# Five buffers for gathered rows instead of six, and a fourth place for the sample's pages and weights

## The chip, the core and the metric

The kernel runs on one core of a Trainium2 chip. The metric is device time in microseconds (us); the profiler's span of one execution, from its first to its last instruction, is a little shorter than that execution's own time. TensorE is called PE, VectorE DVE, ScalarE ACT, GpSimd POOL, and the engine that only issues transfers SP (SyncE).

## What is computed

The reference is one decoder layer for a prompt of 256 tokens and for 8 samples of one token each with a past of 2048 tokens. Attention (selected pages, a window, compressed blocks) and a delta-rule branch are mixed and projected with `w_out`; then an expert layer follows. The part that matters here is the expert layer and the sample's pages:

```python
q = (hb @ w_q).reshape(PEER_BLOCK, PEER_HEADS, 2, PEER_QDIM // 2)
s = einsum('nhpd,pkd->nhpk', q, sub_keys)              # two half keys per head
...                                                    # top 16 of each half, top 16 of the sums: eid, gate
act = gelu(einsum('nd,nhkd->nhk', hb, u_tab[eid]))     # 8 heads x 16 experts = 128 rows of u per token
out = einsum('nhk,nhkd->nd', gate * act, v_tab[eid])   # the same 128 rows of v
```

Each token reads 128 rows of `peer_u` and 128 rows of `peer_v`, 2048 floats each. The samples also read their selected K and V pages from a paged cache by `page_table`, a window of 512 rows, and then `w_out` and `peer_wq` once more for their own eight rows.

## The kernel before

**The gathers.** `ENTRIES` (L1946) lists 528 gathers in one fixed order: for prompt tile 0 128 gathers of `u` rows and 128 of `v` rows, the same for prompt tile 1, then 8 and 8 for the samples (tile NT). One gather brings 128 rows of 8 KB, that is 1,048,576 bytes, into one buffer of the tile `ring`. `pool_gather` (L2579) issues them on POOL's queue at L2606. Gather e goes into `rbuf[e % NBUF]`, and before it POOL waits until the row buffer is used again (L2593): for a `u` row the semaphore `dot`, for a `v` row `v_used`. A `u` gather holds expert h of all 128 tokens, so that one DVE instruction (L2098, called "a dot" below) multiplies and sums it. A `v` gather holds the 128 expert rows of one token, and PE sums them with four matmuls (L2528, "a token"). `NBUF` is 6: `ring[:, 0]`, `ring[:, 1]` and `ring[:, 2]`, two halves each.

**What runs beside the gathers.** In the stage of `u` of tile 0 (PE: `pe_cmp`) the samples' compressed pages are loaded and multiplied. In the stage of `v` of tile 0 PE does `pe_rest` (L2248) between its tokens: the output projection and the expert queries of tile 1, with weights that SP loads into four places (`rest_slot`). In the stage of `u` of tile 1 PE does `pe_samp` (L1604), the samples' scores against 20 items of K (4 of the window, 16 of pages); DVE does steps of `dve_samp` after the numbers of dots in `SAMP_DOTS` (L2213). In the stage of `v` of tile 1 PE does `pe_samp_values` (L1675, 20 items of V) and `pe_samp_rest` (L1722, 32 blocks of `w_out` and `peer_wq`, the "third weight pass") after the tokens in `SAMP_AT` (L2536).

**The sample's places.** Each of these 40 + 32 items is 1 MB. Item i goes into `half_slot[i % 3]` (L1359): the two halves of `ring[:, 3]` and a place in `pT`. `half_free` (L1366) lets item i go when item i - 3 is used (`item_used`, which PE raises). Window items and weight blocks are one transfer of SP. A paged item is eight transfers of 128 KB, four by SP (`sp_samp`, L1385) and four by ACT, which puts them behind its own moves: in `act_samp` (L1542) after every fourth K tile, in `act_samp_values` (L1564) after certain value tiles. SP goes through its list in order and waits at the first item whose place isn't free.

**Fixed pauses of the gathers' users.** DVE starts the first dot only after the eight heads of `dve_queries`; PE does the first step of `pe_rest` and the first block of the expert queries without a token between; the first dot of tile 1 waits for `whole` on ACT and `dve_add` on DVE; POOL makes the samples' constants (`pool_samp_late`, L1409) ahead of gather ("u", 1, 24).

Of the kernel before, what the change touches and what calls it, by code (L numbers as in the profile page):

```python
# [89 lines left out]
def layer_program(nc, io, outs):  # L90
    ctx = ExitStack()
    with ctx:
# [95 lines left out]
        def bank(i):  # L188
            return ps[:, i, :]
# [1166 lines left out]
        wq_full = lambda h: (items_before(2) + 32, items_before(3) + 32, 0)[h % 3] + 16 * (h // 3 + 1)  # L1356


        half_slot = [ring[:, 3, 0:D], ring[:, 3, D:2 * D], third_slot]  # L1359
        half_in = [sem(f"half_in{j}") for j in range(3)]  # L1360
        N_HALVES, N_THIRD = 40, 2 * KD
        paged = lambda i: 4 <= i < 20 or 24 <= i < N_HALVES
        half_count = lambda i: sum(128 if paged(k) else 16 for k in range(i % 3, i + 1, 3))
        ACT_PAGES = (1, 3, 5, 7)

        def half_free(eng, i):  # L1366

            if i >= 3:
                eng.wait_ge(sem("item_used"), i - 2)

        def page_of(i, pp):
            if i < 20:
# [4 lines left out]
        def load_pages(eng, i, pages):  # L1377
            half_free(eng, i)
            for pp in pages:
                page = eng.value_load(pagesb[0:1, page_of(i, pp):page_of(i, pp) + 1], min_val=0, max_val=NPHYS - 1)  # L1380
                eng.dma_start(half_slot[i % 3][:, pp * 256:(pp + 1) * 256],
                              io["cache_sel_kv"][0, bass.ds(page, 1), :, 0 if i < 20 else 1].rearrange("a t h d -> (a t) (h d)")
                              ).then_inc(half_in[i % 3], 16)

        def sp_samp(sp):  # L1385
            win = io["state_win_kv"][0].rearrange("b (t p) s h d -> p (b t) s (h d)", p=P)
            sp.wait_ge(sem("rest_used"), 2 * KD)
            sp.wait_ge(sem("keyscore_mm"), 2 * HEADS)
            for i in range(N_HALVES):
                if paged(i):  # L1390
                    load_pages(sp, i, [pp for pp in range(8) if pp not in ACT_PAGES])
                else:
                    half_free(sp, i)
                    sp.dma_start(half_slot[i % 3].rearrange("p (a c) -> p a c", c=256),
                                 win[:, 8 * (i % 20):8 * (i % 20) + 8, 0 if i < 20 else 1]).then_inc(half_in[i % 3], 16)
            for k in range(N_THIRD):
                i = N_HALVES + k
                half_free(sp, i)
                sp.dma_start(half_slot[i % 3], io["w_out" if k < KD else "peer_wq"][0, (k % KD) * P:(k % KD + 1) * P, :]).then_inc(half_in[i % 3], 16)

        def pool_samp(pool):
            c = sem("samp_consts")
# [128 lines left out]
        def act_samp(act):  # L1531
            act.wait_ge(sem("rest_used"), 2 * KD)
            act.wait_ge(sem("keyscore_mm"), 2 * HEADS)
            for n in range(80):
                if n == SCMP_TURN:
                    act.wait_ge(sem("samp_top"), 1)
                    act.activation(scmp, scmp, ACT.Exp, bias=stop_[:, 0:1], accum_out=stotal[:, 0:1]).then_inc(sem("samp_exp"), 1)
                act.wait_ge(sem("kt_T"), n + 1)
                if n >= 4:
                    act.wait_ge(sem("kt_used"), n - 3)  # L1540
                act.activation(KT[:, n % 4, :], bank(5 + n % 2), ACT.Copy).then_inc(sem("kt_moved"), 1)  # L1541
                i = n // 4 + 3  # L1542
                if n % 4 == 3 and i < 20 and paged(i):
                    load_pages(act, i, ACT_PAGES)
            act.wait_ge(sem("samp_top"), 2)
            act.activation(swin, swin, ACT.Exp, bias=stop_[:, 2:3], accum_out=stotal[:, 2:3]).then_inc(sem("samp_exp"), 1)
            act.activation(ssel, ssel, ACT.Exp, bias=stop_[:, 1:2], accum_out=stotal[:, 1:2]).then_inc(sem("samp_exp"), 1)
            for i in range(2):
                act.wait_ge(sem("samp_pT"), i + 1)
                act.activation(PTs3[:, 8 * i:8 * i + 8, 0:ROWS], v3(bank(5 + i), 0, 8, ROWS), ACT.Copy).then_inc(sem("samp_pt_act"), 1)  # L1550
            act.wait_ge(sem("samp_pT"), 3)
            act.activation(PTw3[:, :, 0:ROWS], v3(bank(7), 0, 4, ROWS), ACT.Copy).then_inc(sem("samp_pt_act"), 1)
            act.activation(PTc, bank(7)[0:NC, 256:320], ACT.Copy).then_inc(sem("samp_pt_act"), 1)
            act.wait_ge(sem("vnew_mm"), 1)
            for i in range(2):
                act.activation(vnew[i], bank(4)[0:ROWS, 128 * i:128 * i + 128], ACT.Copy).then_inc(sem("vnew_moved"), 1)

        def act_samp_values(act):
            for n in range(2 * NB):
                act.wait_ge(sem("pv_mm"), n + 1)  # L1560
                if n >= NB + 2:
                    act.wait_ge(sem("pv_used"), n - NB - 1)
                act.activation(pvw[:, 2 * n:2 * n + 2, :] if n < NB else pvs[n % 2], v3(bank(2 + n % 2), 0, 2, P), ACT.Copy).then_inc(sem("pv_moved"), 1)
                for i in ((24 + (n - 3) // 2,) if n in (3, 5, 7) else (2 * n + 11, 2 * n + 12) if n >= NB else ()):  # L1564
                    if i < N_HALVES:
                        load_pages(act, i, ACT_PAGES)
                yield
# [29 lines left out]
            act_exp(act, NT)  # L1597

        def half_here(pe, i):
            pe.wait_ge(half_in[i % 3], half_count(i))  # L1600

        SCMP_TURN = 12

        def pe_samp(pe):  # L1604
# [20 lines left out]
            def turn(n):  # L1625
                i, col_, p = where(n)
                if n % 4 == 0:
                    half_here(pe, i)
                if n >= 2:
                    pe.wait_ge(sem("kt_moved"), n - 1)  # L1630
                for k in range(4):
                    mm = pe.transpose(bank(5 + n % 2)[:, k * P:(k + 1) * P], half_slot[i % 3][:, col_(k):col_(k) + P], ident[:])  # L1632
                mm.then_inc(sem("kt_T"), 1)
                if n % 4 == 3:
                    pe.wait_ge(sem("kt_T"), n + 1)
                    pe.sem_inc(sem("item_used"), 1)
# [38 lines left out]
        def pe_samp_values(pe):  # L1675
# [8 lines left out]
            def values(n):  # L1684
                b, sel_ = n % NB, n >= NB
                if n >= 2:
                    pe.wait_ge(sem("pv_moved"), n - 1)
                count = PAGES if sel_ else 4
                for k in range(count):
                    i = 24 + 2 * b + k // 8 if sel_ else 20 + b // 2  # L1690
                    if k % 8 == 0:
                        half_here(pe, i)
                    g, at_k = k % 4, k % 8 if sel_ else 4 * (b % 2) + k
                    mm = pe.matmul(bank(2 + n % 2)[32 * g:32 * g + 32, 0:256], (PTs3 if sel_ else PTw3)[:, k, 8 * b:8 * b + 32],  # L1694
                                   half_slot[i % 3][:, at_k * 256:(at_k + 1) * 256], start=k < 4, stop=k >= count - 4)
                    if sel_ and k == 7:
                        mm.then_inc(sem("item_used"), 1)
                mm.then_inc(sem("pv_mm"), 1)
                if sel_ or b % 2 == 1:
                    pe.wait_ge(sem("pv_mm"), n + 1)  # L1700
                    pe.sem_inc(sem("item_used"), 1)
# [20 lines left out]
        def pe_samp_rest(pe):  # L1722
            for half_ in range(2):
                pe.wait_ge(sem("h_ready_s" if half_ else "samp_mixed"), 1)
                for k in range(KD):
                    i = N_HALVES + KD * half_ + k
                    half_here(pe, i)
                    for q in range(4):
                        mm = pe.matmul(bank(2)[32 * q:32 * q + 32, :], mix_s[:, 8 * k:8 * k + 32], half_slot[i % 3][:, 512 * q:512 * q + 512],
                                       start=k == 0, stop=k == KD - 1)  # L1730
                    mm.then_inc(sem("item_used"), 1)
                    if k == KD - 1:
                        pe.wait_ge(sem("item_used"), i + 1)
                        pe.sem_inc(sem("third_sum"), 1)
                    yield
# [211 lines left out]
        ENTRIES += [("u", 1, n) for n in range(SLOTS)] + [("v", 1, n) for n in range(P)]  # L1947
        ENTRIES += [("u", NT, h) for h in range(HEADS)] + [("v", NT, h) for h in range(HEADS)]
        E_OF = {x: e for e, x in enumerate(ENTRIES)}
        NBUF = 6  # L1950
        rbuf = [ring[:, j // 2, (j % 2) * D:(j % 2 + 1) * D] for j in range(NBUF)]
        row_in = [sem(f"row_in{j}") for j in range(NBUF)]
        done_of = lambda e: sum(x[0] == ENTRIES[e][0] for x in ENTRIES[:e + 1])
# [775 lines left out]
```

## Time and profile before

| | us |
|---|---|
| median of 3 runs (2736.68 to 2738.39) | 2737.55 |
| the profiled execution, its own time | 2734.72 |
| its span | 2732.9 |
| DVE busy, PE busy, POOL busy in the span | 1094.4, 1915.0, 772.1 |

The profiled execution lies 2.83 us under the median. In the rows below a time is counted from the start of the span. In a row of the timeline the first two numbers are start and length, and the brackets at its end hold the idle time of that engine just before and what ended it. The DMA share is the mean busy share of the core's 16 transfer engines; where they never run dry it reads 1.01 to 1.04, since the records of neighbouring packets overlap a little.

### The profile page before, as it was taken

Reading aid. Unit: us, or ns where it says so; the run is one execution under the profiler, and the core shown is the slowest. Engines: PE = TensorE matmul, PEld = TensorE weight load, DVE = VectorE, ACT = ScalarE, POOL = GpSimd, SP = SyncE. Lnnn points to the kernel's source line nnn. Section 1 sums busy time; section 2 is a strip of 40 time slices with the busy share of each in tenths; the row PEclk is TensorE's granted clock in tenths of the full one; section 3 lists DMA queues with packets and bytes.
Section 4 is the critical chain, followed back from the end, with each engine's and each line's share of the span. In section 5 each row is a group of like instructions: output and inputs, shape, how many; then the busy total and the mean of one; then the engine's idle time right before and its main releaser. Section 6 shows DMA issues by size and latency. Waiting matters only on the chain.

```text
span 2732.9 us, 30493 instructions
## 1 busy us (share of the span) xinstructions
PE 1915.0 (70%) x11817; PEld 1241.5 (45%) x11817; DVE 1094.4 (40%) x1914; ACT 439.2 (16%) x975; POOL 772.1 (28%) x595
## 2 busy tenths in 40 slices
PE   5799999988889962776738897672764216565673
PEld 1477777868758962665636564120221101110120
DVE  2200003415565398766660117118777850000015
ACT  0100000122163211434400111110221000000011
POOL 1000000000000017434462223337846742222224
PEclk9899999989868985877869999766887556677785
DMA  9799996352026689999999999999999999999997
GB/s 386 274 335 326 348 331 212 114 150 97 11 86 193 211 269 412 413 412 411 412 422 410 419 412 417 413 402 393 406 385 410 360 410 404 401 417 421 421 421 323
DMA packets 284429, 920.20 MB, mean 337 GB/s; under 512 B 22382, under 2 KB 158626, under 8 KB 210106
## 3 DMA queue, kind: packets, MB, share of 16 engines
q0 software_dynamic: 78384, 569.78, 51.1%
q1 hardware_dynamic: 177506, 313.16, 32.1%
q10 hardware_dynamic: 28396, 35.35, 3.6%
q8 instruction: 92, 1.51, 0.2%
q14 instruction: 51, 0.42, 0.0%
HBM read 909.57 MB, written 17.21 MB: 339 GB/s over the span
## 4 chain that ended last, share of the span: by engine, by line
DMA 39%; PE 12%; POOL 9%; DVE 9%; issue 3%; ACT 1%; ACTq 0%; DVEq 0%; POOLq 0%; PEldq 0%
DMA sb_ring<-in_peer_v_dram,sb_modT 20%; DMA sb_ring<-in_peer_u_dram,sb_dist 15%; POOL sb_ring L2606 9%; DVE sb_ring L2098 4%; PE ps L2528 3%; DMA sb_ring<-in_cache_sel_kv_dram 2%; PE ps L1851 2%; PE ps L2284 1%; PE ps L2255 1%; DVE sb_work L2030 1%; DMA sb_pT<-in_cache_sel_kv_dram 1%; DVE sb_work L2027 1%; PE ps L1995 1%; PE ps L1694 0%; PE ps L994 0%
## 5 line engine op out<-in xcount | busy, mean ns | idle before, releaser
L2098 DVE SCALAR_TENSOR_TENSOR sb_ring<-sb_ring,sb_pT 128x2048 f32<-128x2048 f32 x264 | 602.9, 2294 | 210.4 <-DMA sb_ring<-in_peer_u_dram,sb_dist 198.0
L2606 POOL DMA_INDIRECT sb_ring<-in_peer_u_dram,sb_dist x256 | 457.6, 1787 | 496.9 <-DVE sb_ring L2098 309.0
L2528 PE MATMUL ps<-sb_ring,sb_xT 128*32 128x512 f32 x2048 | 338.7, 756 | 217.2 <-DMA sb_ring<-in_peer_v_dram,sb_modT 214.4
L2606 POOL DMA_INDIRECT sb_ring<-in_peer_v_dram,sb_modT x256 | 254.8, 995 | 584.8 <-PE ps L2528 560.0
L418 PE MATMUL ps<-sb_hT,sb_ring 128*128 128x264 f32 x1664 | 374.8, 387 | 0.0
L418 PEld LDWEIGHTS ps<-sb_hT,sb_ring 128*128 128x128 f32 x1664 | 314.8, 190 | 66.0 <-issue 13.0
L2528 PEld LDWEIGHTS ps<-sb_ring,sb_xT 128*32 128x32 f32 x2048 | 50.3, 121 | 442.1 <-DMA sb_ring<-in_peer_v_dram,sb_modT 395.3
L2363 PE MATMUL ps<-sb_ident,sb_ring 128*128 128x128 f32 x512 | 103.2, 359 | 135.7 <-DMA sb_ring<-in_cache_cmp_kv_dram 108.6
L1653 PE MATMUL ps<-sb_work,sb_pT 128*64 128x512 f32 x160 | 98.0, 699 | 94.0 <-ACT sb_work L1541 66.0
L2363 PEld LDWEIGHTS ps<-sb_ident,sb_ring 128*128 128x128 f32 x512 | 77.7, 184 | 158.8 <-DMA sb_ring<-in_cache_cmp_kv_dram 127.2
L2417 ACT ACTIVATE sb_pT<-ps 128x256 f32<-128x256 f32 x256 | 127.3, 660 | 98.8 <-PE ps L2363 98.6
L212 PE MATMUL ps<-sb_ring,sb_work 128*32 128x512 f32 x768 | 102.2, 673 | 27.4 <-DMA sb_ring<-in_w_ada_dram 27.0
L877 POOL DMA_DIRECT2D out_conv_p_dram<-sb_work x1 | 0.8, 752 | 421.2 <-DVE sb_work L572 421.2
L495 DVE TENSOR_SCALAR sb_pT<-ps 128x264 f32<-128x264 f32 x32 | 13.9, 433 | 245.4 <-PE ps L418 245.4
L2027 DVE MAX8 sb_work<-sb_work 128x8 f32<-128x128 f32 (+3 forms) x102 | 31.0, 331 | 193.5 <-ACT sb_work L1587 104.4
L1527 DVE COPY sb_params<-ps 128x32 f32<-128x32 f32 x2 | 0.4, 190 | 185.7 <-PEq L1720 185.7
L1541 ACT ACTIVATE sb_work<-ps 128x512 f32<-128x512 f32 x80 | 46.7, 596 | 169.6 <-PE ps L1632 138.8
L2374 PE MATMUL ps<-sb_pT,sb_work 128*128 128x128 f32 x624 | 71.0, 275 | 0.0
L2374 PEld LDWEIGHTS ps<-sb_pT,sb_work 128*128 128x128 f32 x624 | 70.3, 192 | 0.0
L2456 ACT ACTIVATE sb_pT<-ps 32x512 f32<-32x512 f32 x32 | 18.8, 589 | 309.1 <-PEq L2532 300.5
L1653 PEld LDWEIGHTS ps<-sb_work,sb_pT 128*64 128x64 f32 x160 | 17.0, 149 | 112.0 <-ACT sb_work L1541 68.8
L212 PEld LDWEIGHTS ps<-sb_ring,sb_work 128*32 128x32 f32 x768 | 23.6, 118 | 89.3 <-issue 48.5
(575 smaller groups left out, 2428.0 us busy)
## 6 DMA issues: line engine op xcount, KB each, us to landing
sb_ring<-in_w_ada_dram SPq DMA_DIRECT2D x48, 2048.0 KB, 10.8
sb_ring<-in_w_in_dram SPq DMA_DIRECT2D x26, 2048.0 KB, 14.4
sb_ring<-in_w_out_dram SPq DMA_DIRECT2D x19, 1024.0 KB, 10.1
sb_ring<-in_peer_wq_dram SPq DMA_DIRECT2D x18, 1024.0 KB, 14.4
sb_ring<-in_cache_cmp_kv_dram SPq DMA_DIRECT2D x68, 256.0 KB, 12.0
sb_ring<-in_w_out_dram SPq DMA_DIRECT2D x8, 2048.0 KB, 8.4
sb_ring<-in_cache_cmp_kv_dram ACTq DMA_DIRECT2D x60, 256.0 KB, 10.6
sb_pT<-in_peer_wq_dram SPq DMA_DIRECT2D x14, 1024.0 KB, 15.9
```

Of the source, the lines that this page charges most:

```text
L212: mm = pe.matmul(bank(ada_banks(g)[cb])[32 * k:32 * k + 32, :], cT[:, (4 * kq + k) * 32:(4 * kq + k) * 32 + 32], w[:, k, 512 * cb:512 * cb ...
L418: mm = pe.matmul(bank(c)[:, 0:TC], ring[:, slot, k * 256 + c * P:k * 256 + (c + 1) * P], rhs3[:, k, :], start=k == 0, stop=k == KD - 1)
L1541: act.activation(KT[:, n % 4, :], bank(5 + n % 2), ACT.Copy).then_inc(sem("kt_moved"), 1)
L1653: mm = pe.matmul(bank(2 + chunk % 2)[0:ROWS, :], pair_q(p), KT[:, n % 4, :], start=p == 0, stop=p == PAIRS - 1)
L1851: mm = pe.matmul(bank(c)[:, 0:P], ring[:, wo_slot(m), k * 256 + c * P:k * 256 + (c + 1) * P], mix3[:, k, 0:P], start=k == 0, stop=k == KD - 1)
L2027: mark(c, dve.max(out=v[:, lo:lo + 8], in_=s))
L2098: dve.scalar_tensor_tensor(R3(rows), R3(rows), 1.0, h2r[t] if t < NT else R3(h2w), ALU.mult, ALU.mult, accum_out=(dots if t < NT else dots ...
L2363: mm = pe.transpose(bank(n % 2)[:, c * P:(c + 1) * P], cmp_slot[i % RING][:, pp * 512 + c * P:pp * 512 + (c + 1) * P], ident[:])
L2374: mm = pe.matmul(bank(2 + s)[:, 0:P], w1_at[s * CMP + l], XTs[s][:, l, :], start=l == 0, stop=l == CMP - 1)
L2417: mv = act.activation(XTw[s][:, :, 4 * pp:4 * pp + 4, :], bank(n % 2)[:, 256 * s:256 * s + 256].rearrange("p (h n l) -> p h n l", h=KVH, n ...
L2528: mm = pe.matmul(bank(G % 2)[32 * q:32 * q + 32, :], w, rows[:, 512 * q:512 * q + 512], start=j == 0, stop=j == last)
L2606: pool.indirect_dma_start(rbuf[e % NBUF], None, io["peer_u" if kind == "u" else "peer_v"][0], bass.IndirectOffsetOnAxis(index, 0)).then_in ...
```

## The change

`NBUF` becomes 5, so the second half of `ring[:, 2]` holds no gathered rows any more. It becomes the fourth place `half_slot[3]`. The items go round four places in place of three, `half_free` waits for item i - 4, and ACT issues its four pages of each item one item earlier. Nothing else is different: the same gathers, items, dots and matmuls in the same order.

```diff
-        half_slot = [ring[:, 3, 0:D], ring[:, 3, D:2 * D], third_slot]
-        half_in = [sem(f"half_in{j}") for j in range(3)]
+        half_slot = [ring[:, 3, 0:D], ring[:, 3, D:2 * D], third_slot, ring[:, 2, D:2 * D]]
+        half_in = [sem(f"half_in{j}") for j in range(4)]
...
-            if i >= 3:
-                eng.wait_ge(sem("item_used"), i - 2)
+            if i >= 4:
+                eng.wait_ge(sem("item_used"), i - 3)
...
-                i = n // 4 + 3
+                i = n // 4 + 4
                 if n % 4 == 3 and i < 20 and paged(i):
                     load_pages(act, i, ACT_PAGES)
...
-                for i in ((24 + (n - 3) // 2,) if n in (3, 5, 7) else (2 * n + 11, 2 * n + 12) if n >= NB else ()):
+                for i in ((24 + n // 2,) if n in (1, 3, 5, 7) else (2 * n + 12, 2 * n + 13) if n >= NB else ()):
...
-        NBUF = 6
+        NBUF = 5
```

All the other lines of the diff write `% 4` where `% 3` stood.

## Rows read from the trace of the kernel before

**Rows 1.** The page, part 2: DMA share and GB/s in 40 slices.
```profile
DMA  9799996352026689999999999999999999999997
GB/s 386 274 335 326 348 331 212 114 150 97 11 86 193 211 269 412 413 412 411 412 422 410 419 412 417 413 402 393 406 385 410 360 410 404 401 417 421 421 421 323
```

**Rows 2.** Windows: stretch, engines' busy us (instructions), PEclk, DMA share, GB/s.
```profile
1030.00:2710.00 1680.00, 1005.87 (x6228) 526.07 (x6232) 728.67 (x980) 267.38 (x550) 734.84 (x527) 0.75 1.01 409
1760.00:1830.00 70.00, 45.00 (x225) 5.29 (x226) 0.00 (x0) 0.27 (x1) 26.37 (x29) 0.70 1.01 421
```

**Rows 3.** The page, part 4: the chain that ended last, by engine.
```profile
DMA 39%; PE 12%; POOL 9%; DVE 9%; issue 3%; ACT 1%; ACTq 0%; DVEq 0%; POOLq 0%; PEldq 0%
```

**Rows 4.** The page, part 5: dots, and gathers of u as POOL's instructions.
```profile
L2098 DVE SCALAR_TENSOR_TENSOR sb_ring<-sb_ring,sb_pT 128x2048 f32<-128x2048 f32 x264 | 602.9, 2294 | 210.4 <-DMA sb_ring<-in_peer_u_dram,sb_dist 198.0
L2606 POOL DMA_INDIRECT sb_ring<-in_peer_u_dram,sb_dist x256 | 457.6, 1787 | 496.9 <-DVE sb_ring L2098 309.0
```

**Rows 5.** Windows over the seven gaps, columns as in rows 2.
```profile
1017.00:1027.00 10.00, 6.56 (x33) 4.89 (x33) 9.68 (x15) 7.10 (x16) 4.67 (x3) 0.72 0.50 147
1445.00:1454.00 9.00, 9.00 (x77) 6.64 (x80) 0.00 (x0) 0.00 (x0) 1.87 (x2) 0.95 0.90 336
1572.00:1581.00 9.00, 9.00 (x80) 6.50 (x83) 0.00 (x0) 1.19 (x2) 1.88 (x2) 0.99 0.99 373
1838.00:1846.00 8.00, 6.52 (x19) 2.89 (x18) 7.96 (x10) 4.14 (x7) 6.07 (x3) 0.54 0.68 253
1898.00:1904.00 6.00, 0.00 (x0) 0.00 (x0) 5.96 (x6) 0.00 (x0) 5.39 (x3) 0.50 0.77 281
2020.00:2034.00 14.00, 9.91 (x30) 3.81 (x30) 8.44 (x9) 2.39 (x4) 12.53 (x5) 0.76 0.90 303
2172.00:2184.00 12.00, 11.50 (x72) 8.94 (x68) 7.76 (x8) 1.54 (x4) 11.09 (x4) 0.50 0.53 175
```

**Rows 6.** Timeline of POOL: the gather at each of the seven gaps.
```profile
1021.72 2.75 POOL L2606 DMA_INDIRECT sb_ring<-in_peer_u_dram,sb_dist  x1 [24.48 <-DVE sb_ring L2098]
...
1448.65 0.94 POOL L2606 DMA_INDIRECT sb_ring<-in_peer_v_dram,sb_modT  x1 [10.72 <-PE ps L2528]
...
1575.17 0.94 POOL L2606 DMA_INDIRECT sb_ring<-in_peer_v_dram,sb_modT  x1 [9.63 <-PE ps L2528]
...
1839.32 2.75 POOL L2606 DMA_INDIRECT sb_ring<-in_peer_u_dram,sb_dist  x1 [8.51 <-DVE sb_ring L2098]
...
1897.67 2.69 POOL L2606 DMA_INDIRECT sb_ring<-in_peer_u_dram,sb_dist  x1 [0.27 <-POOL sb_pT L1418]
...
2017.17 11.60 POOL L2606 DMA_INDIRECT sb_ring<-in_peer_u_dram,sb_dist  x1 [9.39 <-DVE sb_ring L2098]
...
2168.97 11.60 POOL L2606 DMA_INDIRECT sb_ring<-in_peer_u_dram,sb_dist  x1 [2.23 <-DVE sb_ring L2098]
```

**Rows 7.** Timeline of DVE: first and last of six dots, and the next.
```profile
2166.41 2.28 DVE L2098 SCALAR_TENSOR_TENSOR sb_ring<-sb_ring,sb_pT 128x2048 f32<-128x2048 f32 x1
...
2177.47 2.28 DVE L2098 SCALAR_TENSOR_TENSOR sb_ring<-sb_ring,sb_pT 128x2048 f32<-128x2048 f32 x1
...
2185.01 2.29 DVE L2098 SCALAR_TENSOR_TENSOR sb_ring<-sb_ring,sb_pT 128x2048 f32<-128x2048 f32 x1 [5.25 <-DMA sb_ring<-in_peer_u_dram,sb_dist]
```

**Rows 8.** Timeline of SP's queue: sample items about 1838 and 1898.
```profile
1846.46 0.37 SPq L1394 DMA_DIRECT2D sb_ring<-in_state_win_kv_dram  x1
...
1862.55 3.66 SPq L1381 DMA_DIRECT2D sb_pT<-in_cache_sel_kv_dram  x4
1921.95 3.65 SPq L1381 DMA_DIRECT2D sb_ring<-in_cache_sel_kv_dram  x4
```

**Rows 9.** Timeline, 2172 to 2186: the next item, a PE step, ACT's four pages.
```profile
2173.58 0.37 SPq L1394 DMA_DIRECT2D sb_pT<-in_state_win_kv_dram  x1
2173.61 6.96 PE L1680 MATMUL ps<-sb_work,sb_cvR 64*128 64x4 f32 x32 [0.17 <-PE ps L1694]
...
2184.23 3.55 ACTq L1381 DMA_DIRECT2D sb_ring<-in_cache_sel_kv_dram  x4
```

**Rows 10.** Timeline of PE: the last token.
```profile
2716.75 1.06 PE L2528 MATMUL ps<-sb_ring,sb_levels 128*32 128x512 f32 x8 [0.81 <-DMA sb_ring<-in_peer_v_dram,sb_small]
```

**Rows 11.** The line of the gathers (L2606): time from issue to landing.
```profile
DMA to landing us min/median/max: 5.7/15.6/28.2
```

More of the change, by code:

```diff
@@ L1356, in layer_program @@
         wq_full = lambda h: (items_before(2) + 32, items_before(3) + 32, 0)[h % 3] + 16 * (h // 3 + 1)
-        half_slot = [ring[:, 3, 0:D], ring[:, 3, D:2 * D], third_slot]
-        half_in = [sem(f"half_in{j}") for j in range(3)]
+        half_slot = [ring[:, 3, 0:D], ring[:, 3, D:2 * D], third_slot, ring[:, 2, D:2 * D]]
+        half_in = [sem(f"half_in{j}") for j in range(4)]
         N_HALVES, N_THIRD = 40, 2 * KD
         paged = lambda i: 4 <= i < 20 or 24 <= i < N_HALVES
-        half_count = lambda i: sum(128 if paged(k) else 16 for k in range(i % 3, i + 1, 3))
+        half_count = lambda i: sum(128 if paged(k) else 16 for k in range(i % 4, i + 1, 4))
         ACT_PAGES = (1, 3, 5, 7)
         def half_free(eng, i):
-            if i >= 3:
-                eng.wait_ge(sem("item_used"), i - 2)
+            if i >= 4:
+                eng.wait_ge(sem("item_used"), i - 3)
         def page_of(i, pp):
@@ L1380, in load_pages @@
                 page = eng.value_load(pagesb[0:1, page_of(i, pp):page_of(i, pp) + 1], min_val=0, max_val=NPHYS - 1)
-                eng.dma_start(half_slot[i % 3][:, pp * 256:(pp + 1) * 256],
+                eng.dma_start(half_slot[i % 4][:, pp * 256:(pp + 1) * 256],
                               io["cache_sel_kv"][0, bass.ds(page, 1), :, 0 if i < 20 else 1].rearrange("a t h d -> (a t) (h d)")
-                              ).then_inc(half_in[i % 3], 16)
+                              ).then_inc(half_in[i % 4], 16)
         def sp_samp(sp):
@@ L1393, in sp_samp @@
                     half_free(sp, i)
-                    sp.dma_start(half_slot[i % 3].rearrange("p (a c) -> p a c", c=256),
-                                 win[:, 8 * (i % 20):8 * (i % 20) + 8, 0 if i < 20 else 1]).then_inc(half_in[i % 3], 16)
+                    sp.dma_start(half_slot[i % 4].rearrange("p (a c) -> p a c", c=256),
+                                 win[:, 8 * (i % 20):8 * (i % 20) + 8, 0 if i < 20 else 1]).then_inc(half_in[i % 4], 16)
             for k in range(N_THIRD):
@@ L1398, in sp_samp @@
                 half_free(sp, i)
-                sp.dma_start(half_slot[i % 3], io["w_out" if k < KD else "peer_wq"][0, (k % KD) * P:(k % KD + 1) * P, :]).then_inc(half_in[i % 3], 16)
+                sp.dma_start(half_slot[i % 4], io["w_out" if k < KD else "peer_wq"][0, (k % KD) * P:(k % KD + 1) * P, :]).then_inc(half_in[i % 4], 16)
         def pool_samp(pool):
@@ L1599, in half_here @@
         def half_here(pe, i):
-            pe.wait_ge(half_in[i % 3], half_count(i))
+            pe.wait_ge(half_in[i % 4], half_count(i))
         SCMP_TURN = 12
@@ L1631, in turn @@
                 for k in range(4):
-                    mm = pe.transpose(bank(5 + n % 2)[:, k * P:(k + 1) * P], half_slot[i % 3][:, col_(k):col_(k) + P], ident[:])
+                    mm = pe.transpose(bank(5 + n % 2)[:, k * P:(k + 1) * P], half_slot[i % 4][:, col_(k):col_(k) + P], ident[:])
                 mm.then_inc(sem("kt_T"), 1)
@@ L1694, in values @@
                     mm = pe.matmul(bank(2 + n % 2)[32 * g:32 * g + 32, 0:256], (PTs3 if sel_ else PTw3)[:, k, 8 * b:8 * b + 32],
-                                   half_slot[i % 3][:, at_k * 256:(at_k + 1) * 256], start=k < 4, stop=k >= count - 4)
+                                   half_slot[i % 4][:, at_k * 256:(at_k + 1) * 256], start=k < 4, stop=k >= count - 4)
                     if sel_ and k == 7:
@@ L1728, in pe_samp_rest @@
                     for q in range(4):
-                        mm = pe.matmul(bank(2)[32 * q:32 * q + 32, :], mix_s[:, 8 * k:8 * k + 32], half_slot[i % 3][:, 512 * q:512 * q + 512],
+                        mm = pe.matmul(bank(2)[32 * q:32 * q + 32, :], mix_s[:, 8 * k:8 * k + 32], half_slot[i % 4][:, 512 * q:512 * q + 512],
                                        start=k == 0, stop=k == KD - 1)
```

## The prediction

> **What bounds the kernel now.** I read the page's slices first. From about 1020 us on the transfer engines are busy nearly all the time, at 360 to 422 GB/s [rows 1]; before that they aren't, but there nothing of this change runs. The windows say it closer: from 1030 to 2710 us the mean DMA share is 1.01, and in a stretch with only gathers and tokens the share is 1.01 at 421 GB/s [rows 2]. No compute engine comes near that: PE is busy 1005.87 of those 1680 us, DVE 728.67. The chain that ended last agrees: DMA has 39% of the whole span, three times the next [rows 3]. So the end of this kernel is the bytes divided by the rate, plus every microsecond in which the transfer engines have nothing to do, plus a short tail. The bytes and their packets stay as they are, so I look only for dry time. A gather is 1,048,576 bytes, and at 421 GB/s that is **2.49 us**, the price of one row buffer.
>
> Ten-microsecond windows over 1017 to 2710 us show seven gaps. Dry time is the full share (1.02, or 1.01 beside `v` gathers) less the share, times the length [rows 5]: 5.2 us at 1017, 1.0 at 1445, 0.2 at 1572, 2.7 at 1838, 1.5 at 1898, 1.7 at 2020 and 5.9 at 2172, some 18 us in all. POOL's rows tell why [rows 6]. At the first four its gather had waited 24.48, 10.72, 9.63 and 8.51 us for a user of rows that was doing something else; at the fifth POOL itself made the samples' constants. These five pauses have a length that other work sets. At the last two a gather took 11.60 us, and that is another mechanism (below).
>
> **The change part by part.** *One row buffer less.* When the users pause, the gathers already issued are all that flows, and POOL can issue nothing. With five buffers the flow ends one row sooner, and the pause ends when it ended before. So each of the five fixed gaps should grow by 2.49 us: **12.5 us**. The least is nothing, if a row is still unfinished when the pause ends; the gap at 1572, with 0.2 us dry, is the nearest to that. The most is 2.49 us each. I take the most, since all five show dry time already.
>
> *The two gaps of 11.60 us.* Here six dots run without a gap, from 2166.41 to 2179.75 us, and the gather issued at 2168.97 ends at 2180.57, 0.82 us after them [rows 6, 7]. POOL's instruction gets in only when DVE stops, and DVE stops when it has no row left. With five buffers the run is one dot shorter: the gather comes 2.21 us sooner (six dots took 2177.47 - 2166.41 = 11.06 us from first to last start, 2.21 each) and the flow ends 2.49 us sooner, net 0.28 us each, **0.6 us** for both. The bounds are a gain of 2.2 us each, if the row isn't missed, and a loss of 2.49 us each. The Trainium skill, in SBUF — State Buffer, section "Who interferes with whom", says that DVE and GpSimd share a port pair, that whoever issues first holds it for the whole instruction, and that the other blocks fully. By that rule one dot would hold a gather, not five; the run's length would not matter, both gaps would cost a full row, and the sum would be 4.4 us higher. The trace decides for the run: 11.60 us are five dots and the gather's own time.
>
> *A fourth place for sample items.* It adds no transfer; SP and ACT issue the same ones, and each item goes out one item earlier. What it could do is put a megabyte into a gap. I look there. At 1017, 1445 and 1572 us the sample stage hasn't begun. At 1838 the three places were full long before, and the next item goes at 1846.46, when item 0 is used [rows 8]; with four places the fourth is full long before too, and the next goes at the same event. At 1898 SP had issued an item at 1862.55 and issues the next at 1921.95 [rows 8]: PE is stopped, and a fourth place would be filled in the 1870s, when the engines are busy anyway. At 2172 one item goes at 2173.58 [rows 9] when an item is used; after the change it is the next one, at the same event. So the fourth place only moves a megabyte to an earlier, full stretch: 0 us, bounds -2.49 us for each of the four gaps in the sample's stages and 0.
>
> *ACT's loads.* Four pages are 3.55 us of ACT's queue [rows 9]. In the values they now also come after tile 1, where ACT's next move is queued behind them; but PE then has 6.96 us of other matmuls [rows 9], which hide them. Without that cover they would cost 3.55 us once. The number of blocks stays the same. In the K stage they are at the same moments as before. SP waits with the same list, and nothing else is queued on it but the final outputs. One semaphore moves from the rows to the places; no instruction is added.
>
> *The steady state and the tail.* With no queue, a buffer's round is a dot of 2.29 us, 0.3 us, a gather of up to 2.75 us, and the landing, 4.44 us after the gather's end (2185.01 - 2180.57) [rows 4, 6, 7]: 9.8 us. Five buffers give 5 x 2.49 = 12.4 us for it, so rows still come at the rate of the transfers: 0 us. At the end PE's last token waits for its row [rows 10], and the last gathers are issued early enough with five buffers by the same round: 0 us, at most one row, 2.49 us.
>
> **The sum** is 12.5 + 0.6 = 13.1 us. The profiled execution took 2734.72 us of its own (span 2732.9 and 1.8 us around it), so it becomes 2747.8; the median of the runs is 2.83 us above it, so I say **2750.6 us**.
>
> **The rivals.**
> *No change.* The rows are not missed where the dry time is small (1445, 1572), and the fourth place covers those at 1838 and 1898; then the gap at 1017 and the two runs of dots cost 2.49 + 0.6 = 3.1 us: 2740.6 us. For it: 6 + 3 and 5 + 4 are the same nine megabytes, and two gaps are barely dry. Against it: the sample's places are full and idle at both later gaps [rows 8].
> *Faster.* The sample's megabyte does go out in the two gaps with runs of dots, because PE goes through its items while POOL is shut out, and the run is shorter: 2.49 + 2.21 = 4.7 us less in each, 9.4 us, and the five pauses cost nothing: 2728.2 us. It decides if, in 2172 to 2184, SP issues two items instead of one. For it: that gap is half dry, 0.53 [rows 5]. Against it: the item goes when PE has used one, and PE has its 6.96 us there.
> *Starved gathers.* If the time from issue to landing, 15.6 us in the median [rows 11], were a latency that fewer buffers don't shorten, a round of 15.6 + 2.3 = 17.9 us would give 3.58 us a row with five and 2.98 with six. Over the 128 dots of tile 1 that is 76 us: 2814 us. Against it: six rows of 2.49 us are 14.9 us, so the 15.6 us are a queue, and a queue gets shorter with one row less.
>
> **How the numbers follow.** The forecast gets 0.66; its own range is 2743 us (two barely dry gaps and one more cost nothing) to 2758 us (both runs of dots cost a full row, and so does the tail). No change gets 0.19, faster 0.08, starved 0.07. To leave out no more than two in ten I take in the forecast and the case of no change: 2737 to 2759 us. A measurement of this kernel can tell about 0.2%, 5.5 us, from no change. Slower by more than that: 0.66 + 0.07 = 0.73; within it 0.19; faster 0.08.
>
> **What would show it.** In the changed profile the same seven windows: the first five about 2.5 us drier each, the gathers of 11.60 us about 9.4 us long, the share elsewhere 1.01 or more, four sample items of SP instead of three before the first dot of tile 1. I am wrong if the dry time of the first five gaps stays as it was, if the share falls between the gaps, or if SP issues items inside gaps where it issued none.

## The result, and the profile after

The changed kernel takes **2753.74 us** (median of five executions, 2750.70 to 2756.36) beside 2737.55 us (five, 2736.55 to 2747.03): the ratio is 1.0060, 95% interval 1.0041 to 1.0079. It is slower by 16.2 us; 13.1 us were forecast, and the time lies inside the range. The profiled execution took 2756.36 us, its span is 2754.6. It is the slowest of the five, and the profiled execution of the kernel before was 2.83 us under its median: the two profiles lie 21.6 us apart, the medians 16.2. What is read from the two profiles below adds up to the larger number.

Where did it go? Two long stretches of the gathers' time, first of the kernel before, then of the changed one (columns as in [rows 2]; the last number is GB/s):

```profile
1000.00:1740.00 740.00, 496.30 (x3530) 375.83 (x3530) 392.92 (x671) 177.23 (x390) 299.89 (x222) 0.81 1.01 409
1740.00:2270.00 530.00, 254.90 (x1121) 89.01 (x1125) 323.76 (x312) 66.97 (x120) 309.94 (x181) 0.69 1.00 397
```

```profile
1000.00:1740.00 740.00, 498.76 (x3506) 375.68 (x3506) 390.19 (x654) 174.72 (x387) 281.81 (x219) 0.81 1.00 404
1740.00:2270.00 530.00, 246.10 (x1037) 88.08 (x1033) 324.92 (x315) 68.31 (x123) 253.87 (x175) 0.67 0.98 386
```

In the first stretch the rate falls by 5 GB/s, in 740 us that is 3.7 MB or 8.8 us at 421 GB/s; in the second, where the samples' work runs beside the gathers of tile 1, by 11 GB/s, which is 5.8 MB or 13.8 us; from 2270 to 2700 us it doesn't fall (415 GB/s in both). The rates are whole numbers, so each of the two is good to some 2 us. The loss is 22.6 us, about what lies between the two spans, and three fifths of it sit in those 530 us. The gaps say it closer. Windows over them, as in [rows 5]:

```profile
1008.00:1023.00 15.00, 5.39 (x26) 4.20 (x27) 14.15 (x36) 5.62 (x12) 3.48 (x2) 0.59 0.57 162
1444.00:1456.00 12.00, 12.00 (x73) 8.94 (x72) 0.00 (x0) 0.00 (x0) 1.87 (x2) 0.74 0.48 183
1576.00:1582.00 6.00, 6.00 (x52) 4.39 (x51) 0.00 (x0) 0.60 (x1) 1.41 (x2) 0.96 0.80 281
1845.00:1857.00 12.00, 12.00 (x79) 9.31 (x78) 11.93 (x12) 5.27 (x7) 6.05 (x3) 0.52 0.55 208
1911.00:1923.00 12.00, 0.00 (x0) 0.00 (x0) 8.20 (x7) 0.00 (x0) 10.34 (x8) 0.50 0.69 260
1935.00:1941.00 6.00, 5.85 (x18) 2.29 (x18) 6.00 (x5) 1.19 (x2) 5.39 (x3) 0.72 0.65 231
2040.00:2052.00 12.00, 10.00 (x39) 3.81 (x37) 6.46 (x7) 2.88 (x5) 10.15 (x5) 0.97 0.82 259
2178.00:2190.00 12.00, 0.23 (x2) 0.24 (x3) 11.79 (x16) 2.11 (x4) 8.36 (x4) 0.50 0.76 289
2193.00:2205.00 12.00, 11.26 (x62) 9.39 (x64) 7.77 (x8) 1.20 (x4) 11.09 (x4) 0.50 0.62 205
```

By the prediction's own measure (full share less the share, times the length) they are 6.8, 6.4, 1.3, 5.6, 4.0, 2.2, 2.4, 3.1 and 4.8 us dry, 36.5 in all where the kernel before had 18.2. The first five answer to the first five of [rows 5]; the sixth, at 1935 us, is new; the seventh answers to that at 2020; the last two were one. The 18.3 us between the sums are most of the time lost, but not all: the first gather of the changed profile is issued at 975.14 us, where it was 977.66, so with the 21.7 us between the spans some 24 us are lost from there on, and 6 of them lie in none of the windows.

POOL's timeline at some of them (the first row, the one at 2037.88 and the last answer to [rows 6]):

```profile
1452.97 0.93 POOL L2606 DMA_INDIRECT sb_ring<-in_peer_v_dram,sb_modT  x1 [13.12 <-PE ps L2528]
...
1934.81 2.75 POOL L2606 DMA_INDIRECT sb_ring<-in_peer_u_dram,sb_dist  x1 [5.00 <-DVE sb_ring L2098]
...
2037.88 8.53 POOL L2606 DMA_INDIRECT sb_ring<-in_peer_u_dram,sb_dist  x1 [10.25 <-issue]
...
2180.69 2.75 POOL L2606 DMA_INDIRECT sb_ring<-in_peer_u_dram,sb_dist  x1 [8.87 <-DVE sb_ring L2098]
2183.74 1.91 POOL L2606 DMA_INDIRECT sb_ring<-in_peer_u_dram,sb_dist  x1 [0.30 <-issue]
2185.95 2.00 POOL L2606 DMA_INDIRECT sb_ring<-in_peer_u_dram,sb_dist  x1 [0.30 <-issue]
2188.26 1.70 POOL L2606 DMA_INDIRECT sb_ring<-in_peer_u_dram,sb_dist  x1 [0.30 <-issue]
2192.19 9.39 POOL L2606 DMA_INDIRECT sb_ring<-in_peer_u_dram,sb_dist  x1 [2.23 <-DVE sb_ring L2098]
```

The gathers at 1934.81 and 2180.69 had waited 5.00 and 8.87 us for DVE, which was doing a block for the samples. In the kernel before the same two had waited 4.19 and 8.03 us, and the windows there are hardly dry: six rows covered these pauses, five don't.

```profile
1917.00:1923.00 6.00, 5.85 (x18) 2.22 (x18) 6.00 (x5) 1.19 (x2) 5.32 (x3) 0.72 1.01 422
2155.00:2167.00 12.00, 0.46 (x4) 0.46 (x5) 11.82 (x15) 1.89 (x2) 8.36 (x4) 0.50 1.00 383
```

The rows at 2037.88 and 2192.19 are the gathers that are shut out while DVE works off its rows, 8.53 and 9.39 us where both were 11.60; at the last it is one dot less. SP's queue and the time from issue to landing answer to [rows 8, 9, 11]:

```profile
1720.56 20.75 SPq L1394 DMA_DIRECT2D sb_ring<-in_state_win_kv_dram  x1
...
2197.52 13.62 SPq L1381 DMA_DIRECT2D sb_ring<-in_cache_sel_kv_dram  x8
```

```profile
DMA to landing us min/median/max: 5.6/12.8/23.4
```

The fourth item of the samples is issued at 1720.56, before the first dot of tile 1, and in the last gap one item is issued, at 2197.52 (its row holds the transfers of two items; the second's begin at 2207.47, behind the gap). A row now lands 12.8 us after its issue in the median, 2.8 less than before, about the 2.49 us of one row.

### The profile page after: what moved, and what is told of

Its sections match the earlier page's. It is cut to its first block, busy times and chain, and to the rows that moved or that the text cites. A ratio compares the mean times of both kernels' runs of the same rounds, so it can differ in the third digit from the quotient of the medians.

```text
span 2754.6 us, 30493 instructions
## 1 busy us (share of the span) xinstructions
PE 1924.9 (70%) x11817; PEld 1241.9 (45%) x11817; DVE 1095.4 (40%) x1914; ACT 438.3 (16%) x975; POOL 706.3 (26%) x595
## 4 chain that ended last, share of the span: by engine, by line
DMA 39%; PE 13%; DVE 9%; POOL 7%; issue 3%; ACT 1%; ACTq 0%; DVEq 0%; POOLq 0%; PEldq 0%
DMA sb_ring<-in_peer_v_dram,sb_modT 20%; DMA sb_ring<-in_peer_u_dram,sb_dist 17%; POOL sb_ring L2606 7%; DVE sb_ring L2098 4%; PE ps L2528 4%; PE ps L1851 2%; PE ps L2284 1%; DMA sb_ring<-in_cache_sel_kv_dram 1%; PE ps L2255 1%; DVE sb_work L2030 1%; DVE sb_work L2027 1%; PE ps L1995 1%; PE ps L1694 0%; PE ps L994 0%; PE ps L1178 0%
## 5 line engine op out<-in xcount | busy, mean ns | idle before, releaser
L2606 POOL DMA_INDIRECT sb_ring<-in_peer_u_dram,sb_dist x256 | 394.9, 1542 | 580.0 <-DVE sb_ring L2098 400.7
L2528 PE MATMUL ps<-sb_ring,sb_xT 128*32 128x512 f32 x2048 | 348.9, 772 | 237.8 <-DMA sb_ring<-in_peer_v_dram,sb_modT 235.0
L2606 POOL DMA_INDIRECT sb_ring<-in_peer_v_dram,sb_modT x256 | 251.8, 983 | 592.5 <-PE ps L2528 572.9
L495 DVE TENSOR_SCALAR sb_pT<-ps 128x264 f32<-128x264 f32 x32 | 13.8, 432 | 245.8 <-PE ps L418 245.8
```

What stands on the lines that cost most here:

```text
L2528: mm = pe.matmul(bank(G % 2)[32 * q:32 * q + 32, :], w, rows[:, 512 * q:512 * q + 512], start=j == 0, stop=j == last)
L2606: pool.indirect_dma_start(rbuf[e % NBUF], None, io["peer_u" if kind == "u" else "peer_v"][0], bass.IndirectOffsetOnAxis(index, 0)).then_in ...
```

## Experiments

**Theory A:** each row buffer less takes 2.49 us of cover from every pause in the issue of gathers, and the place for sample items is worth nothing. Twelve kernels; each ratio is against executions of the kernel before on the same chip.

| kernel | median us | ratio to before, 95% interval |
|---|---|---|
| five rows, three places | 2753.82 | 1.0065 (1.0048 to 1.0081) |
| six rows, two places | 2753.88 | 1.0063 (1.0042 to 1.0085) |
| four rows, four places | 2800.04 | 1.0242 (1.0219 to 1.0266) |
| before, two pauses cut | 2733.96 | 0.9989 (0.9974 to 1.0003) |
| after, two pauses cut | 2748.84 | 1.0037 (1.0024 to 1.0049) |
| after, dots wait for gathers | 2751.89 | 1.0053 (1.0035 to 1.0070) |
| before, three pauses cut | 2730.79 | 0.9981 (0.9969 to 0.9993) |
| after, sample blocks split | 2746.32 | 1.0040 (1.0024 to 1.0056) |
| before, sample blocks split | 2732.60 | 0.9984 (0.9969 to 0.9998) |
| before, split and early dots | 2727.76 | 0.9974 (0.9960 to 0.9989) |
| after, all pauses cut | 2741.96 | 1.0020 (1.0008 to 1.0033) |
| before, split, early dots, waits | 2745.43 | 1.0036 (1.0020 to 1.0052) |

### The two halves of the change

Five rows alone (the kernel before with one line changed):

```diff
-        NBUF = 6
+        NBUF = 5
```

> Row buffers 6 to 5, sample items keep their three places (the freed megabyte lies unused). Theory A (the row buffer alone costs, one row of 2.49 us in each pause that other work sets; the fourth place is worth nothing): 2751 to 2757 us, as with the whole change. Rival P (the fourth place has a price of its own): if it gains a row in each of the four gaps of the sample stages, 2759 to 2764 us without it; if it costs (the loads collide with the gathers), 2744 to 2749 us.

2753.82 us, the changed kernel's time: the row buffer is the whole loss, and the step from three places to four is worth nothing that intervals of some 5 us either way can show. Then six rows with a place taken away:

```diff
-        half_slot = [ring[:, 3, 0:D], ring[:, 3, D:2 * D], third_slot]
+        half_slot = [ring[:, 3, 0:D], third_slot]
...
-            if i >= 3:
-                eng.wait_ge(sem("item_used"), i - 2)
+            if i >= 2:
+                eng.wait_ge(sem("item_used"), i - 1)
```

(and ACT issues its four pages of each item one item later, where the change issues them one earlier; the places go round by `% 2`).

> Six row buffers as before, and one place for sample items taken away (two in place of three). Theory A: places are full and idle in the gaps whatever their number, so 2736 to 2741 us, no change. Rival P: a place is worth up to a row in each of the four gaps of the sample stages, or PE waits for items and holds up the tokens: 2743 us or more.

2753.88 us: theory A missed here. The loss isn't in the gaps looked at before but behind them, in `v` of tile 1, where the samples' steps run between tokens: the last dot of tile 1 ends at 2239.39 us, in the kernel before at 2239.86. A row of PE's timeline of this kernel and one of the kernel before:

```profile
2382.59 1.93 PE L1694 MATMUL ps<-sb_pT 128*32 128x256 f32 x16 [10.80 <-DMA sb_pT<-in_cache_sel_kv_dram]
...
2416.82 1.94 PE L1694 MATMUL ps<-sb_ring,sb_pT 128*32 128x256 f32 x16 [7.92 <-DMA sb_ring<-in_cache_sel_kv_dram]
```

Two windows of this kernel, the first over one of its gaps, and then one of the kernel before:

```profile
2379.00:2394.00 15.00, 11.23 (x72) 4.17 (x72) 0.00 (x0) 0.38 (x1) 3.62 (x4) 0.59 0.62 198
2240.00:2440.00 200.00, 106.79 (x725) 34.97 (x725) 0.07 (x1) 6.30 (x17) 49.99 (x54) 0.67 0.96 374
```

```profile
2240.00:2440.00 200.00, 125.17 (x825) 36.59 (x825) 2.74 (x10) 6.51 (x18) 58.08 (x62) 0.69 1.03 407
```

PE stands 10.80 us for a page item and has no token in that time, so rows pile up and POOL stops; (1.01 - 0.62) x 15 = 5.9 us are dry. With three places PE waits there too, four times, 3.25 to 7.92 us and 21.6 us in all; with two it is nine times, up to 12.59 us and 65.0 us in all; in the changed kernel, with four, it is twice, 0.88 and 3.92 us. But with three places the share over those 200 us stays at 1.03, with two it is 0.96. So the fourth place does shorten PE's waits, and yet it is worth nothing, because nothing was dry in them. A place has a price only where PE's wait for an item lasts longer than the row buffers cover.

### A second row buffer less

```diff
-        NBUF = 5
+        NBUF = 4
```

> The changed kernel with one more row buffer taken away (four rows, four places). Theory A: the eight pauses of the changed profile lose another 2.49 us each, 20 us, and short pauses that five rows cover become dry: 2772 to 2790 us; the round of 9.8 us just fits into 4 x 2.49 = 9.96 us, so the share between the gaps stays near 1.0. Rival L (what counts is a fixed time from issue to landing, 12.8 us in the changed profile, plus a dot of 2.3 us): 15.1 / 4 = 3.8 us a row in place of 2.49 in the 256 dots, over 300 us more.

2800.04 us, 46 us more than the changed kernel and 10 above theory A's upper end; the 300 us of rival L are out. Windows of this kernel, and then one of the changed kernel and one of the kernel before:

```profile
1040.00:1400.00 360.00, 225.72 (x1552) 201.72 (x1552) 240.10 (x209) 127.43 (x273) 154.46 (x106) 0.78 1.01 406
1454.00:1468.00 14.00, 14.00 (x58) 8.68 (x57) 0.00 (x0) 0.00 (x0) 0.83 (x1) 0.61 0.43 161
```

```profile
1040.00:1400.00 360.00, 230.76 (x1552) 206.60 (x1552) 250.53 (x218) 128.09 (x273) 158.78 (x111) 0.76 1.02 413
...
1040.00:1400.00 360.00, 229.10 (x1552) 205.30 (x1552) 250.63 (x220) 128.16 (x273) 173.91 (x111) 0.76 1.02 413
```

The gaps grew as expected (at 1454 us (1.01 - 0.43) x 14 = 8.1 us dry). What was not expected: in the 360 us from 1040 on, with no long gap, the rate is 406 GB/s beside 413, at almost the same share. Four buffers no longer carry the stream, though the round of 9.8 us fits into 9.96; that a round which at times is longer is the reason is likely, but not shown. The kernel before has 413 GB/s over the same stretch, so five rows do carry it. The 7 GB/s are 6 us of the 46; how the rest divides between longer pauses and new ones was not worked out.

### The pauses at 1446 and 1898 us

In both kernels POOL's constants are spread over gathers 22 to 27, and PE's zero row gets a step of its own, after token 1 where it ran after token 3:

```diff
+            for bk in rest_bank:
+                pe.matmul(bank(bk), cvR[NC:NC + 1, 0:P], cvR[NC:NC + 1, 0:512], start=True, stop=False)
+            yield
             for k in range(KD):
...
-                if (kind, t, n) == ("u", 1, 24):
-                    pool_samp_late(pool)
+                if kind == "u" and t == 1 and 22 <= n <= 27:
+                    if n == 22:
+                        late = pool_samp_late(pool)
+                    next(late, None)
```

> Six rows, three places as before; two pauses made shorter: POOL's constants of the samples go one at a time between gathers 22 to 27 of tile 1 in place of all at once ahead of gather 24, and PE's four matmuls of the zero row become a step of their own after token 1 of tile 0 (the next step comes after token 3 as ever). Theory A (the time is lost in the pauses): the gaps at 1446 and 1898 us, 0.6 to 1.1 and 1.4 us dry in the profile of before, close: 1.5 to 2.5 us less than before, near the limit of what can be told. Rival S (the change's loss is spread over the stream, slower packets and not pauses): no change here, and none in the next one.

> The changed kernel (five rows, four places) with the same two pauses made shorter. Theory A: the gap at 1446 us (6.4 us dry) and the one at 1911 us (3.8 us) close but for 1 or 2 us, so 2743 to 2748 us, some 8 us less than the changed kernel, and the distance to the six-row kernel with the same two edits falls from 17 or 18 us to about 10. Rival S: 2751 to 2756 us, and the distance stays.

The six-row kernel can't be told from before, and in its profile neither gap closed, against theory A ((1.01 - 0.73) x 6 = 1.7 and (1.02 - 0.75) x 6 = 1.6 us are dry):

```profile
1440.00:1446.00 6.00, 6.00 (x30) 2.79 (x30) 0.00 (x0) 0.00 (x0) 1.87 (x2) 0.55 0.73 266
1906.00:1912.00 6.00, 0.00 (x0) 0.00 (x0) 5.82 (x5) 0.00 (x0) 5.42 (x3) 0.50 0.75 276
```

The five-row kernel's median is 4.9 us under the changed kernel's, 0.8 above theory A's upper end; the intervals of the two ratios overlap a little. Its windows:

```profile
1440.00:1456.00 16.00, 16.00 (x128) 10.34 (x121) 0.00 (x0) 0.00 (x0) 5.61 (x6) 0.92 1.00 408
1911.00:1925.00 14.00, 0.85 (x1) 0.29 (x2) 12.54 (x25) 1.40 (x4) 11.44 (x8) 0.50 0.77 286
```

The gap at 1446 us is gone in this profile, but PE's granted clock was 0.92 over the window, and the next section shows the gap closed at such a clock without the edit too; in the last kernel of these experiments, with the edit and PE's clock at 0.60, 3.2 us are dry there. So it isn't shown that the edit closed it. The gap at 1911 is not gone: (1.02 - 0.77) x 14 = 3.5 us. POOL's timeline between two gathers shows why spreading doesn't help there:

```profile
1904.91 2.01 POOL L2613 DMA_INDIRECT sb_ring<-in_peer_u_dram,sb_dist  x1 [0.27 <-POOL sb_pT L1417]
1906.93 1.93 POOL L1419 IOTA sb_pT<- 64x2048 f32 x1
1909.13 2.76 POOL L2613 DMA_INDIRECT sb_ring<-in_peer_u_dram,sb_dist  x1 [0.27 <-POOL sb_pT L1419]
```

A gather takes 2.01 and 2.76 us here, since a dot keeps it waiting, and 0.27 us lie ahead of it: that is a dot's time already, so each constant put between is a gather late. What has to go is POOL's work, not its order. The distance between the two kernels is 14.9 us; it was 16.2, and about 10 were expected. Here theory A missed, and these two kernels alone would not decide against rival S.

### PE's clock in the pause at 1446 us

The three profiles with five rows and nothing changed up to there don't agree. The four matmuls of the zero row (eight records) in the kernel before and in the changed kernel, and then in the one with split blocks (next but one), whose instructions are those of the changed kernel up to this point:

```profile
1436.63 4.78 PE L2253 MATMUL ps<-sb_cvR 1*128 1x512 f32 x8
...
1438.55 7.19 PE L2253 MATMUL ps<-sb_cvR 1*128 1x512 f32 x8
```

```profile
1438.85 3.70 PE L2257 MATMUL ps<-sb_cvR 1*128 1x512 f32 x8
```

The window from 1439 to 1442 us of the changed kernel, and four windows of the split one:

```profile
1439.00:1442.00 3.00, 3.00 (x4) 1.04 (x4) 0.00 (x0) 0.00 (x0) 0.86 (x1) 0.50 1.01 421
```

```profile
1439.00:1442.00 3.00, 3.00 (x8) 1.25 (x8) 0.00 (x0) 0.00 (x0) 0.94 (x1) 1.00 1.03 431
1444.00:1456.00 12.00, 12.00 (x96) 8.89 (x95) 0.00 (x0) 0.00 (x0) 2.80 (x3) 0.92 0.96 372
2030.00:2060.00 30.00, 21.54 (x71) 7.94 (x72) 23.05 (x23) 5.75 (x10) 18.34 (x10) 0.83 1.04 401
2184.00:2198.00 14.00, 13.26 (x79) 11.46 (x79) 10.74 (x10) 2.82 (x8) 11.23 (x3) 0.50 0.70 244
```

The granted clock is 0.50 (1.2 GHz) in the one and 1.00 (2.4 GHz) in the other, 7.19 us become 3.70, and the dry time at 1444 to 1456 us is 6.4 and 0.6 us. With five rows and three places it was 7.19 and 5.9 us; where dots wait for gathers (next section), with this step as it was, 3.69 and 0.1 us. So this term is no fixed 2.49 us: it is between nothing and 5.4 us, by the clock that PE happens to have. In the five profiles with six rows and this step as it was, the matmuls take 4.41 to 4.81 us four times and 6.16 once (where dots wait for gathers); as a step of its own they took 7.19 us in three kernels and 3.93 in one. What PE did just before: in the two profiles with 7.19 us it had waited 2.51 and 2.00 us for the row of the token ahead, in the two with 3.70 and 3.69 us 1.19 and 1.22 us. With six rows the waits, 0.45 to 1.43 us, don't order the times (0.82 us stands before the 6.16). Whether five rows make the lower clock more likely stays open.

### Dots that wait for gathers

```diff
+                ahead = E_OF["u", t, n] + NBUF - 3
+                if ENTRIES[ahead][:2] == ("u", t) and t < NT:
+                    dve.wait_ge(sem("issued"), ahead + 1)
                 dve.wait_ge(here, count)
...
                                         ).then_inc(row_in[e % NBUF], 16)
+                step(pool, sem("issued"), pool.memset(tick, 0.0))
```

> The changed kernel, in which POOL counts each gather that it has issued (with a one-element memset) and dot n of a tile waits until the gather of row n + 2 has been issued, so that no more than three dots can run while a gather is shut out. Theory A (a gather gets in when DVE stops, so the runs of dots at 2037 and 2181 us make those gaps): no gather of u takes more than 7 us, and the dry time of 2.4 and 7.6 us there falls by half: 2747 to 2751 us. Rival H (DVE holds off POOL for one instruction at a time and the gaps come from the pauses ahead of the runs): the long gathers get shorter but the gaps stay, and the waits and 528 memsets cost: 2753 to 2762 us.

2751.89 us can't be told from the changed kernel; it lies between the two ranges. The longest gather of `u` is 4.72 us. Its windows at two of the gaps, the middle one over the pause ahead of the last:

```profile
2030.00:2054.00 24.00, 18.44 (x65) 7.00 (x64) 16.62 (x16) 5.16 (x9) 17.82 (x16) 0.93 1.05 390
2169.00:2177.00 8.00, 0.00 (x0) 0.00 (x0) 7.79 (x8) 2.04 (x3) 4.27 (x4) 0.50 0.37 129
2181.00:2192.00 11.00, 10.26 (x65) 8.48 (x65) 9.15 (x9) 2.82 (x8) 7.81 (x7) 0.50 0.75 276
```

At 2040 us nothing is dry any more. At the end of the run of dots 3.0 us are, where 4.8 were, but the dry time of the pause ahead of it rose from 3.1 to 5.2 us: at this gap it is as rival H had it, the long gather is gone and the dry time stays. The same with six rows, on top of the best kernel below:

> Six rows, three places, DVE's blocks split, early dots, and dots that wait until the gather of row n + 3 has been issued (POOL counts them with a one-element memset). Theory A (behind DVE's last block a gather stays shut out while all the rows that have landed are worked off, 11.60 us with six rows and 9.39 with five in every profile so far, and that is what makes the last gap): no gather of u above 7 us, the gap at 2172 to 2187 us (0.62, about 6 us dry) falls to 3 us or less, 2723 to 2726 us. Rival H (the gap comes from the pause ahead of it, and waits and memsets cost): 2728 us or more.

Here the waits cost 17.7 us (rival H's 2728 us or more is met, but it named no size), although the longest gather is 4.46 us. Its profile is of the fastest of twelve executions (2735.86 us), so it doesn't show where the rest goes. That is left open; a handshake with every gather is no remedy.

### The first gap, and DVE's blocks

The first edit puts four dots between DVE's heads of queries, in the six-row kernel with two pauses cut:

```diff
                 dve_head(dve, P, 0, h, [ks0[h % 2][:, half] for half in range(2)])
+                if h in (4, 6):
+                    dve_dots(dve, 0, h - 4, h - 2)
...
-            dve_dots(dve, 0, 0, 4)
             dve_gates(dve, 0)
```

> Six rows, three places, the two pauses made shorter, and the first one too: dots 0 to 3 of tile 0 move from behind DVE's eight heads of queries to between them (two after head 4, two after head 6), so that POOL's gathers 6 to 9 needn't wait for 24 us. Theory A: the gap at 1018 to 1027 us (5.2 us dry) closes and the rows gathered earlier fill the stretch at 990 to 1000 us, whose share is 0.37: 2726 to 2732 us, faster than both kernels. Rival: DVE's heads end 9 us later, and what waits for them (ACT's exponentials, the compressed pages) ends the stage later: 2737 us or more.

2730.79 us, within what was expected, though not to be told from the 2733.96 us without these dots. The second edit cuts DVE's two blocks:

```diff
+            yield
...
-        SAMP_DOTS = (26, 30, 38, 56, 76, 94, 100, 104)
+        SAMP_DOTS = (26, 30, 38, 56, 58, 60, 76, 94, 100, 102, 104, 108)
```

(four of these `yield`s: two among the ranks, two around the additions over `ssel`).

> The changed kernel, and DVE's two long blocks of the samples (some 9 us each, behind dots 56 and 100 of tile 1) are done in three pieces each, two dots apart; the last block goes behind dot 108 in place of 104. Nothing else is moved, no buffer added. Theory A (dry time is a pause less what the row buffers cover; a block of 8.9 us is more than five rows cover, and behind it the dots run without a gap and shut POOL out): the gaps at 2041 and 2178 to 2205 us, 2.4 and 7.6 us dry, close but for 2 or 3 us: 2744 to 2749 us, and no gather of u takes more than 7 us. Rival (the loss sits elsewhere: slower packets, PE at its lower clock): 2751 to 2756 us. The stretch up to 1600 us is that of the changed kernel, so PE's four matmuls of the zero row show whether their 7.19 us come back.

> The kernel before (six rows, three places) with the same split of DVE's two blocks. Theory A: the gaps at 2026 and 2170 to 2185 us, 1.8 and 5.9 us dry, close but for 2 us: 5 to 6 us less than before; against the five-row kernel with the split it stays 13 to 17 us ahead. Rival: no change.

2746.32 us with five rows, as theory A had it, though the interval overlaps that of the changed kernel, and 2.9 us less than before with six, half of what it had. The windows of the five-row kernel stand above: at 2030 to 2060 us the share is 1.04, the gap is gone; at 2184 to 2198 us (1.02 - 0.70) x 14 = 4.5 us are still dry, with a gather of 9.39 us, where none above 7 was expected. The gather behind DVE's last block stays out however the blocks are cut, 11.60 us in the six-row kernel.

Both edits on six rows:

> Six rows, three places, DVE's blocks split, and dots 0 to 3 of tile 0 between the heads of queries (without the two other edits of the run with three pauses). Theory A: 5 us from the first gap and 5 to 6 us from the last two, 10 to 11 us less than before, some 2726 us: the fastest so far. Rival: what is gained early is given back in later pauses: 2731 us or more.

2727.76 us: 0.26% faster than before, the fastest of all; 7.8 us, where theory A had 10 to 11. Of its windows the first gap has closed, and the last has not ((1.02 - 0.62) x 15 = 6.0 us):

```profile
1018.00:1027.00 9.00, 0.00 (x0) 0.01 (x1) 8.33 (x36) 0.00 (x0) 1.26 (x2) 0.50 0.96 323
2172.00:2187.00 15.00, 13.52 (x84) 9.71 (x84) 9.67 (x9) 1.57 (x5) 13.48 (x6) 0.54 0.62 222
```

And five rows with early dots, the zero row as a step of its own and split blocks:

> The changed kernel (five rows, four places) with the pauses at 1018, 1446, 2037 and 2181 us cut (dots between the heads, the zero row as a step of its own, DVE's blocks split). Theory A: 6 + 6 + 7 us less than the changed kernel: 2733 to 2739 us, level with the kernel before and its six rows; against the six-row kernel with split blocks and early dots 8 to 12 us stay. Rival (a row buffer is worth its 18 us whatever the pauses): 15 us or more slower than that six-row kernel.

2741.96 us, 3 us above theory A's range and not level with the kernel before; 14.2 us behind the six-row kernel just shown (in which the zero row is as it was), between theory A's 8 to 12 and the rival's 15. Its windows:

```profile
1026.00:1034.00 8.00, 4.23 (x18) 3.35 (x19) 7.42 (x17) 3.68 (x8) 0.84 (x1) 0.50 0.54 190
1440.00:1449.00 9.00, 9.00 (x44) 4.52 (x43) 0.00 (x0) 0.00 (x0) 1.87 (x2) 0.60 0.66 239
1911.00:1920.00 9.00, 0.00 (x0) 0.00 (x0) 6.36 (x6) 0.00 (x0) 7.74 (x6) 0.50 0.56 205
1932.00:1944.00 12.00, 10.16 (x33) 3.50 (x31) 9.44 (x12) 2.88 (x5) 10.54 (x4) 0.87 0.71 253
```

3.8, 3.2, 4.1 and 3.7 us dry: the first pause had only moved, PE had its lower clock at 1440 us (0.60 over the window), and the two at 1911 and 1932 us, which no edit cut, hold a row each and more. In the six-row kernel neither of those two is dry (share 1.02 over 1885 to 1935 us). So the rival's number came nearer, though what the profile shows is theory A's reason: many pauses were left. A kernel without those pauses was not run.

## Why the prediction was right, and where it wasn't

- **The bound.** Right. The share between the gaps is 1.01 or more, the rate over 1040 to 1400 us is the same 413 GB/s, and three quarters of the loss stand in gaps.
- **Five pauses at 2.49 us.** The sum was right by compensation: 12.5 forecast, and 1.6, 5.4, 1.1, 2.9 and 2.5 us measured, 13.5. The mis-sized term is that at 1446 us: I took PE's pause as fixed, and it was 13.12 us where it had been 10.72, 2.4 us more, which is what the zero row's matmuls took more at the lower clock (7.19 for 4.78 us). The split kernel's profile has the same term at nothing.
- **Pauses that six rows just cover.** This step was missing. I listed only gaps that were dry already. The pause at 1934.81 (2.2 us) and that ahead of the last run of dots (3.1 us) were covered before and are not now; the rule, pause less cover, holds for them too.
- **The two runs of dots, 0.3 us each.** At the two places the mechanism was right, the gathers take 8.53 and 9.39 us and not 11.60, and at the last run itself 4.8 us are dry instead of 5.9. But the two gaps grew by 0.7 and, with the pause ahead, 2.0 us: 2.7 us, not 0.6. That POOL's instruction gets in only when DVE stops was said too widely: already in the kernel before three gathers got in (2.75, 1.91 and 2.00 us) during the four dots from 2154.90 us on.
- **The fourth place, 0 us.** Right, shown by the kernel with three places. Its reason missed PE's waits for items, which the fourth place does shorten (21.6 us in all with three, 4.8 with four); they were covered. With two places they aren't.
- **Steady state and tail, 0 us.** Right for five rows. For four the same bound would have said 0, and the rate fell. From the last token's end to the end of the span it is 15.1 us in both profiles.
- **The rivals.** No change and faster are out. Starved gathers is out: the time to landing fell with the queue.

The gaps sum to 18.3 us of the 24 lost in the profiled executions; the rest isn't assigned. The median is 3.1 us above the forecast, but between the two profiles the loss is 8.5 us above it: that the number came so near with two pauses left out is in part luck.

## What to carry to other kernels

When transfers bound a kernel, price a buffer by going through every pause in their issue, also those not yet dry: each costs the pause less what the buffers cover. Don't take the pause as fixed if it is an engine's work at a clock that changes. A freed buffer is worth something elsewhere only where somebody waits for what would lie in it for longer than the other buffers cover.

## What was not expected of the hardware

In the changed profile the dots run without a gap from 2178.12 to 2187 us and again from 2189.63 us. During the first run and the block behind it four gathers get in one after another, 2.75, 1.91, 2.00 and 1.70 us; in the second one gather stays out for 9.39 us, until DVE has no row left. The Trainium skill, SBUF — State Buffer, section "Who interferes with whom", says of DVE's two-port modes that whoever issues first has the port pair shared with GpSimd for the whole instruction, and that a DVE instruction with two inputs in SBUF, as the dot is, contends with a GpSimd instruction that reads SBUF. If the dot holds the pair in the same way, a gather waits for one dot: the first run agrees, the second doesn't. What tells the two runs apart was not found; behind DVE's last block it was always the long wait (9.39 us with five rows, 11.59 or 11.60 with six, in eleven profiles) where dots didn't wait for gathers. With four rows it was 4.96 us, and there the gather was through while the last of four dots without a gap was still running.
